# Scale and shift of the first norm: row sums on TensorE instead of VectorE, and x asked for first

**Trace summary.** The page is one execution under the profiler, slowest core; times in us unless marked ns, Lnnn a source line. Parts: engine busy times, 40 slices in busy tenths (PEclk is TensorE's granted clock), DMA queues, the critical chain, the costliest instruction groups (busy, mean ns, idle before and its releaser), DMA issues.

```text
span 664.3 us, 9148 instructions
## 1 busy us (share of the span) xinstructions
PE 629.5 (95%) x3577; PEld 336.9 (51%) x3579; DVE 164.5 (25%) x274; ACT 131.8 (20%) x289; POOL 66.9 (10%) x154
## 2 busy tenths in 40 slices
PE   5999999999989999999999999999999999999984
PEld 5786786544765454453535535354353535354341
DVE  3734677941950000100001000010100000010104
ACT  4111432450712111111111111111111111111112
POOL 4800030040003010110101001010110101000000
PEclk9999999899889999999999999999999999999997
DMA  8999999696609699999999999999999999999981
GB/s 310 341 361 389 409 408 386 264 421 274 252 12 397 259 391 424 420 422 422 421 420 423 421 423 421 423 421 421 422 422 423 421 423 421 422 421 420 422 365 67
DMA packets 44810, 249.22 MB, mean 375 GB/s; under 512 B 5265, under 2 KB 5325, under 8 KB 18157
## 3 DMA queue, kind: packets, MB, share of 16 engines
q1 hardware_dynamic: 42304, 244.33, 90.2%
q0 software_dynamic: 1008, 3.31, 1.4%
q10 hardware_dynamic: 1470, 1.22, 0.5%
HBM read 247.78 MB, written 1.07 MB: 375 GB/s over the span
## 4 chain that ended last, share of the span: by engine, by line
PE 59%; DMA 31%; DVE 5%; ACT 2%; issue 1%; SPq 1%; DVEq 0%; ACTq 0%
DMA W<-in_w_up_dram 27%; PE PS L1541 23%; PE PS L1556 8%; PE PS L1471 4%; DMA W<-in_w_ada_dram 3%; PE PS L1213 3%; PE PS L1257 3%; PE PS L1481 3%; PE PS L1374 3%; PE PS L1514 2%; PE PS L1269 2%; PE PS L1251 2%; PE PS L1571 1%; DVE MOD L798 1%; PE PS L1141 1%
## 5 line engine op out<-in xcount | busy, mean ns | idle before, releaser
L1541 PE MATMUL PS<-W,XT 128*64 128x512 f32 x1024 | 228.0, 594 | 10.3 <-DMA W<-in_w_up_dram 10.1
L1541 PEld LDWEIGHTS PS<-W,XT 128*64 128x64 f32 x1024 | 75.2, 137 | 147.9 <-issue 146.8
L1556 PE MATMUL PS<-W,HT 128*64 128x512 f32 x448 | 99.2, 595 | 0.0
L1084 DVE COPY XT<-PS 128x512 f32<-128x512 f32 x16 | 11.1, 691 | 243.4 <-PE PS L1471 243.4
L1556 PEld LDWEIGHTS PS<-W,HT 128*64 128x64 f32 x448 | 30.9, 137 | 61.0 <-issue 61.0
L1068 DVE SCALAR_TENSOR_TENSOR YL<-PS,gcol,YH 128x1024 fp32r<-128x1024 f32 x15 | 19.3, 1284 | 144.2 <-ACT YH L709 144.2
L1471 PEld LDWEIGHTS PS<-OH,H 128*128 128x128 bf16 x768 | 44.6, 115 | 12.2 <-issue 12.2
L1471 PE MATMUL PS<-OH,H 128*128 128x128 bf16 x768 | 47.0, 222 | 0.0
L798 DVE SCALAR_TENSOR_TENSOR MOD<-W,cS,MOD 128x2048 f32<-128x2048 f32 x16 | 37.5, 2346 | 11.8 <-DMA W<-in_w_ada_dram 11.2
L1481 PEld LDWEIGHTS PS<-ident,GU 128*128 128x128 f32 x256 | 32.6, 196 | 14.6 <-issue 13.0
L1481 PE MATMUL PS<-ident,GU 128*128 128x128 f32 x256 | 38.0, 291 | 0.7 <-ACT GU L722 0.7
(11 more groups left out here) (225 smaller groups left out, 508.8 us busy)
## 6 DMA issues: line engine op xcount, KB each, us to landing
W<-in_w_gate_dram SPq DMA_DIRECT2D x64, 1024.0 KB, 18.8
W<-in_w_up_dram SPq DMA_DIRECT2D x64, 1024.0 KB, 21.5
W<-in_w_down_dram SPq DMA_DIRECT2D x60, 1024.0 KB, 18.7
W<-in_w_ada_dram SPq DMA_DIRECT2D x16, 1024.0 KB, 8.6
W<-in_w_in_dram SPq DMA_DIRECT2D x12, 1024.0 KB, 7.7
W<-in_w_ada_dram SPq DMA_DIRECT2D x16, 512.0 KB, 5.3
W<-in_w_out_dram SPq DMA_DIRECT2D x4, 1024.0 KB, 7.2
V<-in_w_down_dram SPq DMA_DIRECT2D x4, 1024.0 KB, 14.1
```

The source lines that it names most:

```text
L1541: last = nc.tensor.matmul(PS[rows, u // 2, :], XT[:, k, rows], unit_at(i, odd, unit_of(u, which), p)[:, q * FF:(q + 1) * FF], start=(k == ...
L1556: last = nc.tensor.matmul(PS[rows, 2 + q % 2, :], HT[:, k, rows], unit_at(i, odd, unit_of(u, which), p)[:, q * FF:(q + 1) * FF], start=(k ...
```

**Starting point.**

| what | us |
|---|---|
| profiled execution, its own time | 666.02 |
| its span in the profile | 664.3 |
| TensorE busy, of the span | 629.5 (95%) |
| VectorE busy, of the span | 164.5 (25%) |
| first matmul of the projections begins | 23.87 |
| last one of the four half passes ends | 55.97 |
| one square pass of ScalarE over 128 x 1,024; reading its sum; root of it | 1.06; 0.19; 0.30 |
| VectorE copy of 128 x 512 from PSUM, mean | 0.69 |
| TensorE, 512 columns with a full 128-column weight, one record (a float32 matmul leaves two) | 0.43 |

**Reference program.**

```python
mod = jax.nn.silu(c) @ w_ada[l] + b_ada[l]
sh1, sc1, g1, sh2, sc2, g2 = jnp.split(mod, 6, axis=-1)
h = rmsnorm(x, pre_mix_gain[l]) * (1.0 + sc1[:, None]) + sh1[:, None]
y = token_mixer(h, w_in[l], ...)      # begins with proj = h @ w_in
...                                   # second norm, then a mixture of 32 experts
```

**Change tried.** The eight chunks of silu(c) are each repeated over 32 columns (`cS32`) and made the stationary side; the 512 columns of a `w_ada` block stream past. Four chunks go to the four strips of 32 PSUM partitions, so a bank holds four partial sums, each 32 times over. ScalarE (shift) or VectorE (scale) copies the bank to `MOD`, and TensorE turns it into columns with a vector `pick` that takes one partition of each strip. `x` is asked for on SyncE's queue ahead of all weights, and three units may be in flight instead of two. Further matmuls (`keep_warm`) are put between; their result is not used. The VectorE row sums are gone.

```diff
-AHEAD = 2
+AHEAD = 3
...
+        cS32 = S[:, 1, 1, 0:DC * 32].rearrange("p (k q) -> p k q", q=32)
...
+            for t in range(TT):
+                sp.dma_start(X[:, t, :], x[0, t * P:(t + 1) * P, :]).then_inc(x_in[t], 16)
...
-                for t in range(TT):
-                    act.dma_start(X[:, t, :], x[0, t * P:(t + 1) * P, :]).then_inc(x_in[t], 16)
                 act.wait_ge(c_mm, 1)
+                nc.scalar.activation(cS32, PS[:, 0, 0:DC].rearrange("p (k q) -> p k q", q=1).to_broadcast([P, DC, 32]), ACT.Silu).then_inc(c_silu, 1)
                 nc.scalar.activation(cS[:], PS[:, 0, 0:DC], ACT.Silu).then_inc(c_silu, 1)
                 act.dma_start(tabT[:], rel_bias.rearrange("b h -> h b")).then_inc(tab_in, 16)
...
-            act.wait_ge(xT_mm, 2 * TT)
             for half in range(2):
+                act.wait_ge(rows_mm, rows_done(0, half))
+                nc.scalar.copy(MOD[:, half * HALF:(half + 1) * HALF], PS[:, 3, :]).then_inc(shift_rows, 1)
                 act.wait_ge(scale_ready, half + 1)
-                act.wait_ge(shift_mm, 2 * half + 1)
-                nc.scalar.copy(shcol[:, 4 * half:4 * half + 2], PS[:, 3, 0:2]).then_inc(shift_ready, 1)
+                act.wait_ge(shift_mm, half + 1)
+                nc.scalar.copy(shcol[:, 4 * half:4 * half + 4], PS[:, 3, 0:4]).then_inc(shift_ready, 1)
+                act.wait_ge(xT_mm, 2 * TT)
...
+            dve.wait_ge(consts, 2)
+            nc.vector.tensor_reduce(pick[:], ident[:, 0:97:32], AX.X, ALU.add).then_inc(pick_ready, 1)
 
             def inverse(n):
                 dve.wait_ge(stat_std, n + 1)
                 nc.vector.reciprocal(st[:, 48 + n:49 + n], st[:, n:n + 1]).then_inc(stat_inv, 1)
 
+            inverse(0)
+            inverse(1)
             for half in range(2):
-                for k in range(DC):
-                    if half or k not in ON_TENSOR:
-                        first(1, k, half)
-                first(0, 0, half)
-                first(0, 1, half)
-                if half == 0:
-                    inverse(0)
-                    inverse(1)
-                first(0, 2, half)
+                dve.wait_ge(rows_mm, rows_done(1, half))
+                nc.vector.tensor_copy(MOD[:, D + half * HALF:D + (half + 1) * HALF], PS[:, 2, :]).then_inc(scale_rows, 1)
                 dve.wait_ge(scale_mm, half + 1)
                 dve.wait_ge(gcol_ready, 1)
                 four = slice(4 * half, 4 * half + 4)
                 nc.vector.scalar_tensor_tensor(scol[:, four], PS[:, 2, 0:4], 1.0, gcols[:, four], ALU.add, ALU.mult).then_inc(scale_ready, 1)
-                for k in range(3, DC - 1):
-                    first(0, k, half)
-                first(0, DC - 1, half, 0, HALF // 2)
-                first(0, DC - 1, half, HALF // 2, HALF)
-
                 dve.wait_ge(xT_mm, 2 * TT)
-                dve.wait_ge(shift_mm, 2 * half + 2)
-                link(nc.vector.tensor_copy(shcol[:, 4 * half + 2:4 * half + 4], PS[:, 2, 0:2]))
+                dve.wait_ge(scale_ready, half + 1)
+                dve.wait_ge(shift_ready, half + 1)
...
+            def keep_warm(n):
+
+                for i in range(n):
+                    nc.tensor.matmul(PS[:, 1, P:2 * P], ident[:], ident[:], start=True, stop=True)
+
+            def rows(part, half):
+
+                pe.wait_ge(c_silu, 1)
+                if half:
+                    pe.wait_ge(scale_ready if part else shift_ready, 1)
+                elif not part:
+                    pe.wait_ge(gcol_ready, 1)
+                for k in range(DC):
+                    at = UNIT_AT["first", part, 2 * half + k // 4]
+                    pe.wait_ge((unit_in if k % 4 > 1 else first_in)[at], 16)
+                    q = slice(32 * (k % 4), 32 * (k % 4) + 32)
+                    last = nc.tensor.matmul(PS[q, 3 - part, :], cS32[:, k, :], W[at][:, k % 4 * HALF:(k % 4 + 1) * HALF],
+                                            start=(k < 4), stop=(k >= 4))
+                    if k >= 4:
+                        last.then_inc(rows_mm, 1)
+
+            def columns(part, half, biasR, done):
+
+                pe.wait_ge(ada_b_in, 32)
+                pe.wait_ge(pick_ready, 1)
+                pe.wait_ge(scale_rows if part else shift_rows, half + 1)
+                nc.tensor.matmul(PS[:, 3 - part, 0:4], biasR, ident[0:DC, 4 * half:4 * half + 4], start=True, stop=True)
                 for col in range(4):
+                    at = part * D + half * HALF + col * P
+                    last = nc.tensor.matmul(PS[:, 3 - part, col:col + 1], MOD[:, at:at + P], pick[:],
+                                            start=False, stop=True, skip_group_check=True)
+                last.then_inc(done, 1)
...
-            scale_columns(0)
+            keep_warm(8)
             for t in range(TT):
                 pe.wait_ge(h_ready, t + 1)
                 for half in range(2):
@@ -1223,18 +1202,30 @@
                         last = nc.tensor.transpose(PS[:, 4 + k // 2, (k % 2) * SEQ + t * P:(k % 2) * SEQ + (t + 1) * P],
                                                    Hn[:, t, k * P:(k + 1) * P], ident[:])
                     last.then_inc(xT_mm, 1)
-            shift_columns(0)
+            rows(1, 0)
+            keep_warm(3)
+            columns(1, 0, scaleR, scale_mm)
+            keep_warm(8)
+            rows(0, 0)
+            keep_warm(2)
+            columns(0, 0, shiftR, shift_mm)
             pe.wait_ge(bank_zero, 1)
             pe.wait_ge(gcol_ready, 1)
+            pe.wait_ge(c_silu, 2)
             clear(0)
             clear(1)
             half_projection(0, 0, range(4))
             clear(4)
             clear(5)
-            scale_columns(1)
-            half_projection(1, 0, range(3))
-            shift_columns(1)
-            half_projection(1, 0, [3])
+            half_projection(1, 0, [0])
+            rows(1, 1)
+            half_projection(1, 0, [1])
+            columns(1, 1, scaleR, scale_mm)
+            half_projection(1, 0, [2])
+            rows(0, 1)
+            half_projection(1, 0, [3], (0, 1))
+            columns(0, 1, shiftR, shift_mm)
+            half_projection(1, 0, [3], (2, 3))
             half_projection(0, 1, range(4))
             half_projection(1, 1, range(4))
```

More of the change, by code:

```diff
@@ L117, in build @@
         cS = sb("cS", [P, DC])
+        pick = sb("pick", [P, 1])
         st = sb("st", [P, 64])
@@ L181, in build @@
         spare_in = {u: sem(f"spare_in{u}") for u in SPARES}
-        ada_used, first_used, win_used = sem("ada_used"), sem("first_used"), sem("win_used")
+        ada_used, rows_mm, win_used = sem("ada_used"), sem("rows_mm"), sem("win_used")
+        scale_rows, shift_rows, pick_ready = sem("scale_rows"), sem("shift_rows"), sem("pick_ready")
         first_in = {n: sem(f"first_in{n}") for n, unit in enumerate(UNITS) if unit[0] == "first"}
@@ L231, in output_chunk, with rows_done @@
             return g if g < N_DIFF else 4 + g
-        ON_TENSOR = (2, 3, 6, 7)
-        FIRST_DONE = {(1, 0): 2, (1, 1): 4, (0, 0): 8, (0, 1): 13, (1, 2): 17, (1, 3): 21, (0, 2): 25, (0, 3): 30}
+        def rows_done(part, half):
+            return 4 * (2 * half + 2 - part)
         def by_twos(eng, two):
@@ L327, in wait_reader @@
                 if kind == "first":
-                    sp.wait_ge(first_used, FIRST_DONE[a, b])
-                    if a == 1:
-                        sp.wait_ge(scale_mm, b // 2 + 1)
+                    sp.wait_ge(rows_mm, rows_done(a, b // 2))
                 elif kind == "ada":
@@ L529, in _ @@
                 act.wait_ge(gain_mm, 1)
-                nc.scalar.copy(gcols[:], PS[:, 1, 0:DC]).then_inc(gcol_ready, 1)
+                nc.scalar.copy(gcols[:], PS[:, 3, 0:DC]).then_inc(gcol_ready, 1)
             def root_mean(n, source, squares):
@@ L849, in _ @@
             dve.wait_ge(ada_b_rest, 16)
+            dve.wait_ge(c_silu, 2)
             for n in range(2):
@@ L1153, in _ @@
             column(PS[:, 0, 0:DC], cR, c_in).then_inc(c_mm, 1)
-            column(PS[:, 1, 0:DC], gainR, pre_gain_in).then_inc(gain_mm, 1)
+            column(PS[:, 3, 0:DC], gainR, pre_gain_in).then_inc(gain_mm, 1)
             def transpose_h(t, before_h, bank):
@@ L1162, in transpose_h @@
                     last.then_inc(hT_mm, 1)
[L1164 to L1182, removed]
-                for col in range(4):
-                    last = add_rows(PS[:, 2, col:col + 1], 1, 4 * half + col)
-                last.then_inc(scale_mm, 1)
@@ L1202, in clear, with half_projection @@
                 nc.tensor.matmul(PS[:, bank, :], zero[:, 0:P], zero, start=True, stop=True)
-            def half_projection(b, upper, slices):
+            def half_projection(b, upper, slices, ks=None):
                 arrived(("win", b, upper))
@@ L1208, in half_projection @@
                 for s in slices:
-                    for k in range(4 * upper, 4 * upper + 4):
+                    for k in (range(4 * upper, 4 * upper + 4) if ks is None else ks):
```

**Predicted.** TensorE was taken as the bound: projections at about 26 us plus a 20.2 us stretch put the upper passes near 46, 3 to 4 us late; 3.2 was taken, giving 670.9 us, range 667.6 to 673.8.

**After the run.** The kernel now needs 1.0% more time.

The changed kernel took 674.13 us (median of four runs, 669.32 to 676.23) against 667.72 us: a ratio of 1.0103, 95% interval 1.0077 to 1.013. It is slower: the medians are 6.4 us apart, and the ratio, which is taken over the runs and not from the two medians, makes it 6.9 us. The profiled execution is the quickest of the four, at 669.32 us, 4.8 us under the median; its span is 667.6 us, where that of before was 664.3 us. So the place of the loss is read from the profile, and its size from the four runs.

A forecast was written before the change was run, and what follows sets the result against it.

The forecast's parts named there:

- Nothing hides a delay of TensorE before the experts: From first projection to experts: TensorE hardly waits and expert weights stop in a full ring, so delay moves the end one for one.
- The early x: At the start: ScalarE can square from 7.77 us, first scaled tile at about 12.2, transposes (3.65 us) end near 15.8.
- the case for the other side: At the start: TensorE at full speed through transposes, warming overlaps waiting, projections begin at 21.7 us; time 667.4 us.
- Four 32-column strips run at once: In TensorE's row sums: if four strips give a quarter of a full weight's 0.43 us, eight blocks cost 1.7 us.
- The projections begin at about 26 us: After the transposes: rows, copies, columns, warming and hT in one row take 10.3 us; projections begin near 26, not 23.87.
- The stretch from there is 20.2 us: First projection to upper passes: lower passes 13.8, upper rows 3.4, columns 2.6, clear 0.4; 20.2 us instead of 18.2.
- The discount: On the upper passes' delay of 3 to 4 us: 3.2 taken, since transposes, columns and warming may be somewhat quicker.

**Why the prediction was wrong.**

The main cause of the measured outcome is the move of the upper half's row sums to TensorE, in a stretch of 18.2 us (from the first projection to the upper half passes) in which TensorE had been idle for 0.61 us only. With these sums put back on VectorE the ratio to the kernel before is 1.0029 instead of 1.0103 (4.9 us less), and 1.0010 instead of 1.0108 (6.5 us less) where the warming matmuls behind the transposes are left out as well; moved alone into the kernel before, they give 1.0065 (4.3 us); their bare matmul time, added to the kernel before with no use of the result, gives 1.0046 (3.1 us). On VectorE these sums ran beside the passes of the projections, and the 0.61 us were all that TensorE waited for them.

The prediction said slower, and named this cause. Its time, 670.9 us in a range to 673.8, was too low: measured were 674.13 us. Step by step:

- **Nothing hides a delay of TensorE before the experts.** Right. The upper passes began 5.5 us late, the output projection 5.7, the experts' first gather 5.1. That the end moves one for one can't be read from the spans, as the time from that gather to the end differs by up to 3.1 us between the profiled executions; the timings, 6.4 us between the medians, bear it out roughly.
- **The early x.** Right as to ScalarE (the first scaled tile at 11.9 us, foreseen 12.2). The transposes were put at 3.65 us; they took 2.13 in this execution, and 3.01 to 3.63 in three kernels with the same program up to there. So the case for the other side, full speed through the transposes and projections from 21.7 us on, came true in its first half and not in its second.
- **Four 32-column strips run at once.** Right: 16 records in 1.85 us, foreseen 1.7. A single full-width record takes 0.43 us, 6.9 us for sixteen, so the strips gain a factor of 3.7. The Trainium skill, in "TensorE: Matmul & The Clock Gate", "Measured speedup vs the span model", has three column tiles of 32 at a factor of 2.38, and the trace agrees in kind, with a higher factor at four strips of float32.
- **The projections begin at about 26 us.** Right in the sum (25.70), with two errors that cancelled: the transposes ended 1.7 us before the time foreseen, and the row behind them took 11.6 us instead of 10.3. The step from the columns to the first pass alone was 1.5 us, against 0.8, since both chunks of ScalarE must be there. This is a delay of 1.8 us, as foreseen within 0.3.
- **The stretch from there is 20.2 us.** This is the term of the sum that was mis-sized: it was 21.9 us, in the changed kernel and, with what a slower first pass cost taken off, in both other kernels with the real upper rows on TensorE (the changed one without warming, and the one of before with only these rows moved). The upper rows took 3.7 us, not 3.4. The lower passes took 14.7 us, not 13.8: 7.15 for the first, where the trace of before had 7.14 already and half of 13.8 is 6.9; and 7.5 for the second, which is cut into five pieces between rows and columns. And TensorE stood 0.54 us before the upper passes, because only a half slice of four records was left behind the last columns to cover the copy and the hT step, where before a whole slice of eight had covered it (so it did, without a wait, where the upper rows were put back on VectorE in the order of before); this wait was not in the sum at all.
- **The discount.** The sum gave 46 us for the upper passes, 3.9 us late, and 3.2 was taken, for transposes, columns and warming that "may be somewhat quicker". The columns were not (1.3 us) and the warming was 1.9 against 2.1. With 21.9 us the sum would have given a delay of 5.5 us from the measured start of the projections, 5.8 from 26 us: 673.3 to 673.6, inside the range and 0.6 to 0.9 us under the measured time.

The rest of the loss, some 2 us, lies in the lower half and the start: with only the upper rows back on VectorE 0.29% (0.07 to 0.51) is left, and without the warming matmuls as well 0.10% (−0.11 to 0.31). The upper rows alone and what is left without them add up to 0.94% of the 1.03. The new loads alone cost 0.13% (−0.07 to 0.32), which can't be told from nothing. How these small shares divide stays open, since the clock at the start differs between executions by as much as they are.

The early scaled tiles, 4.9 us before the old time, brought nothing to the end. By the timelines they only moved what the in-order row behind them had to wait for: before, VectorE summed the shift rows while TensorE transposed; after, TensorE does both, one behind the other.

**What to carry to other kernels.**

Work that runs on a slower engine beside a saturated one can be nearly free (here it cost a wait of 0.61 us); moved to the saturated engine it cost its full time, though that engine does it three times faster (3.7 us here, against 16 blocks at 0.75 us on VectorE). Before such a move, add up the time of the saturated engine in that very stretch, with the new work, and with what cutting its long blocks into pieces costs (here 7.5 us in five pieces against 7.15 in one) and the waits that lose their cover. A sum with several terms in one row should not be rounded down because some terms may overlap: each overlap has to be named.

**What the runs showed of the hardware.**

- TensorE's speed at the start differs between executions of the same instructions. The 16 transposes took 2.13, 3.01 and 3.63 us in three kernels with the same instructions ahead of them. In the second, the granted clock was 0.50 (1.2 GHz) from 13 to 16 us. In the third, it was 1.00 from 12 to 16 us, and they were slow nevertheless.
- In four of the six kernels built to find the cause, the granted clock fell to 0.50 (1.2 GHz) in the first pass of the projections and rose again while TensorE was busy all along: 8.83 to 10.18 us instead of 7.14. All four had the new loads, as had the changed kernel, in which the clock stayed at 1.00 in that pass; whether the loads have a part in it is not shown. In a fifth, with the old loads, the pass took 9.71 us with the granted clock at 1.00. Only the records' spacing shows that case (ten records in 4 us), not the row of the granted clock.
- The Trainium skill says in "TensorE: Matmul & The Clock Gate", "Part 4: PE-mode transpose", that the full clock does not engage for transposes. The trace differs: in the changed kernel a transpose's record came every 0.133 us, against 0.228 in the kernel before. The measurement decides: transposes can run at the faster rate. The warming matmuls ahead of them, which ended 1.8 us earlier, do not secure it: with the same ones ahead the transposes took 3.63 us, 0.227 each, in another kernel.
